# Modulation products of a decoder layer in float32, dealt over four column groups of TensorE

## What was changed

All 24 products take the raw float32 weights; the splitting of the modulation weights on ScalarE and GpSimd, the split condition and their buffers are gone. The eight slices of the contraction are dealt in turn over four groups of 32 columns: slice k writes to PSUM partitions 32(k % 4) onward, so that each group holds a partial sum of two slices. The stationary operand is widened from 9 to 32 columns (the 23 behind are the next slices' conditions, or cleared space at the end). ScalarE copies out all 128 partitions, and the two turning matmuls multiply with `fold4`, four 9 x 9 identities stacked 32 partitions apart, which adds the partial sums as well. A product whose second piece lies at the ring's start is issued as two matmuls of 128 columns in each slice. The last four products get a PSUM place each and are issued together, three before the square sum and one after it. Filler matmuls are added: four before the columns of each of the first eight products but the first, and 16 after the last four.

```diff
-        cT = keep("cT", [P, KT, NSEQ])
+        cT = keep("cT", [P, KT * NSEQ + 24])
+        fold4 = keep("fold4", [P, NSEQ])
...
-        mrow = at("mrow", [NSEQ, 2, 2 * P], Z_AT)
-        mrow2 = at("mrow2", [2 * NSEQ, 2, 2 * P], pos_sq)
-        mHi = at("mHi", [P, 2, 2, KT, P], C_AT, F32R)
-        mLo = at("mLo", [P, 2, KT, P], C_AT + 16384, F32R)
+        mrow = at("mrow", [P, 4, 2 * P], Z_AT)
+        mrow2 = at("mrow2", [P, 2, 2 * P], pos_sq)
...
+        def mod_place(m):
+
+            if m < NMA:
+                return m % 2, 0
+            if m < NMS:
+                return 4 + m % 2, 0
+            return (6, 2, 3, 0)[m - NMS], 0
...
# SyncE, load(p)
-                    elif NMA <= i < NMS:
-                        sp.wait_ge(s_mlo, 2 * (i - NMA) + u + 1)
# GpSimd, the weight stream
-                elif NMA <= i < NMS:
-                    pool.wait_ge(s_mhi, 2 * (i - NMA) + u + 1)
-                    if i > NMA:
-                        pool.wait_ge(s_modp, i)
-                    pool.tensor_tensor(mLo[:, u], raw[:, p % RAW], mHi[:, i % 2, u].bitcast(F32),
-                                       ALU.subtract).then_inc(s_mlo, 1)
# TensorE, mod_rows
-                if m >= NMS:
-                    pe.wait_ge(s_modr, m)
-                elif m >= 2:
+                if 2 <= m < NMS:
                     pe.wait_ge(s_modr, m - 1)
+                bank, c = mod_place(m)
                 for k in range(KT):
-                    last = mm(ps[0:NSEQ, mod_bank(m), 0:2 * P], cT[:, k, :], raw[:, p:p + 2, k, :], start=(k == 0), stop=(k == KT - 1))
-                last.then_inc(s_modp, 1)
-
-            def mod_rows_split(m):
-
-                pe.wait_ge(s_mlo, 2 * (m - NMA + 1))
-                pe.wait_ge(s_modr, m - 1)
-                for k in range(KT):
-                    for w in (mLo, mHi[:, m % 2]):
-                        last = mm(ps[0:2 * NSEQ, mod_bank(m), 0:2 * P], c2[:, k, :], w[:, :, k, :],
-                                  start=(k == 0 and w is mLo), stop=(k == KT - 1 and w is not mLo))
+                    g = 32 * (k % 4)
+                    for u0, n in ((0, 2),) if p + 1 < RAW else ((0, 1), (1, 1)):
+                        s = (p + u0) % RAW
+                        last = mm(ps[g:g + 32, bank, c + P * u0:c + P * (u0 + n)], cT[:, NSEQ * k:NSEQ * k + 32], raw[:, s:s + n, k, :],
+                                  start=(k < 4 and u0 == 0), stop=(k >= 4 and u0 + n == 2))
                 last.then_inc(s_modp, 1)
# TensorE, mod_columns
-                    if NMA <= m < NMS:
-                        last = mm(ps[:, bank, c + NSEQ * u:c + NSEQ * (u + 1)], mrow2[:, m % 2, u * P:(u + 1) * P], ident2[:],
-                                  start=True, stop=True)
-                    else:
-                        last = mm(ps[:, bank, c + NSEQ * u:c + NSEQ * (u + 1)], mrow[:, m % 2, u * P:(u + 1) * P],
-                                  ident[0:NSEQ, 0:NSEQ], start=True, stop=True)
+                    last = mm(ps[:, bank, c + NSEQ * u:c + NSEQ * (u + 1)], mod_tile(m)[:, u * P:(u + 1) * P], fold4[:],
+                              start=True, stop=True)
# TensorE, the opening
                 if m:
+                    keep_busy(4, ps[:, 7, 0:P])
                     mod_columns(m - 1)
# TensorE, before the query units
-            mod_rows(NMS)
+            pe.wait_ge(s_ev, U_PQ - 1)
+            for m in range(NMS, NMOD - 1):
+                mod_rows(m)
             square_sum(1)
-            mod_rows(NMS + 1)
-            mod_columns(NMS)
-            mod_rows(NMS + 2)
-            mod_columns(NMS + 1)
-            mod_rows(NMS + 3)
-            mod_columns(NMS + 2)
-            mod_columns(NMS + 3)
+            pe.wait_ge(s_ev, U_PQ)
+            mod_rows(NMOD - 1)
+            for m in range(NMS, NMOD):
+                mod_columns(m)
+            keep_busy(16, ps[:, 6, 0:P])
# ScalarE
-            def mod_hi(m):
...
-                    nc.scalar.copy(mHi[:, m % 2, u], raw[:, p % RAW]).then_inc(s_mhi, 1)
...
             mod_rows_out(NMS)
+            mod_rows_out(NMS + 1)
             rms(1)
-            mod_rows_out(NMS + 1)
+            mod_rows_out(NMS + 2)
+            mod_rows_out(NMS + 3)
             h_hi_samples(1, 0, KT)
             for k in range(KT):
                 h_hi(1, k)
-                if k == 1:
-                    mod_rows_out(NMS + 2)
-                if k == 5:
-                    mod_rows_out(NMS + 3)
# VectorE
+            nc.vector.memset(cT[:, KT * NSEQ:], 0.0).then_inc(s_cz, 1)
+            nc.vector.tensor_reduce(fold4[:], ident[:].rearrange("p (g c) -> p c g", g=4)[:, 0:NSEQ], AXX, ALU.add).then_inc(s_const, 1)
-            tt(c2[:, :, NSEQ:], cT[:], c2[:, :, 0:NSEQ].bitcast(F32), ALU.subtract).then_inc(s_c2, 1)
```

More of the change, by code:

```diff
@@ L180, in build @@
         dsel = keep("dsel", [P, NH, GR])
-        R0 = pos[0] + 64
+        R0 = pos[0] + 32
         assert R0 % 256 == 0 or R0 % 128 == 0
@@ L254, in build @@
         n0 = mix("n0", [P, NH, NB])
+        nso = mix("nso", [P, NH, NB])
         at_ = TAIL + 6 * 2176 + 256
@@ L261, in build @@
         rcol = at("rcol", [P, 2, NH + 1, NH], at_ + 1664)
-        nso = at("nso", [P, NH, NB], at_ + 1824)
         bsel = at("bsel", [8, CT, P], MIX_AT)
-        c2 = at("c2", [P, KT, 2 * NSEQ], MIX_AT + 2048, F32R)
-        ident2 = at("ident2", [2 * NSEQ, NSEQ], MIX_AT + 2048 + 576)
-        id2 = at("id2", [2 * NSEQ, NSEQ], Z_AT + 4096)
-        mrow = at("mrow", [NSEQ, 2, 2 * P], Z_AT)
-        mrow2 = at("mrow2", [2 * NSEQ, 2, 2 * P], pos_sq)
-        mHi = at("mHi", [P, 2, 2, KT, P], C_AT, F32R)
-        mLo = at("mLo", [P, 2, KT, P], C_AT + 16384, F32R)
+        mrow = at("mrow", [P, 4, 2 * P], Z_AT)
+        mrow2 = at("mrow2", [P, 2, 2 * P], pos_sq)
         sc = at("sc", [P, NST, HP, NKEY], Z_AT)
@@ L360, in build, with mod_tile @@
         y_rows = h_rows
+        def mod_place(m):
[4 more added lines that the diff above has]
+            return (6, 2, 3, 0)[m - NMS], 0
+        def mod_tile(m):
+            return mrow2[:, m % 2] if NMA <= m < NMS else mrow[:, m % 2 if m < NMA else m - NMS]
         def late_bank(n):
@@ L383, in build @@
         s_modt = sem("mod_rows_transposed")
-        s_mhi = sem("mod_weights_hi_ready")
-        s_mlo = sem("mod_weights_lo_ready")
-        s_c2 = sem("conditions_split")
+        s_cz = sem("spare_conditions_cleared")
         s_mods = sem("mod_columns_read")
@@ L509, in _ @@
         def _(sp):
-            sp.dma_start(cT[:], a["cT"]).then_inc(s_cond, 16)
+            sp.dma_start(cT[:, 0:KT * NSEQ], a["cT"].rearrange("p k s -> p (k s)")).then_inc(s_cond, 16)
             def load(p):
@@ L610, in _ @@
             pool.memset(bsel[:], 1.0)
-            pool.memset(id2[:], 0.0)
             link(pool.memset(sel[:], 0.0))
@@ L619, in _ @@
                                pattern=[[-1, P]], channel_multiplier=1)
-            for q in range(2):
-                link(pool.affine_select(out=id2[:], in_=id2[:], compare_op=ALU.not_equal, fill=1.0, base=-q * NSEQ,
-                                        pattern=[[-1, NSEQ]], channel_multiplier=1))
             pool.affine_select(out=sel[:], in_=sel[:], compare_op=ALU.not_equal, fill=1.0, base=0,
@@ L700, in unit @@
                 last.then_inc(s_pj, 1)
[L702 to L706, removed]
             def mod_rows(m):
@@ L750, in _ @@
             pe.wait_ge(s_silu, 1)
+            pe.wait_ge(s_cz, 1)
             for m in range(NMA):
@@ L753, in _ @@
                 if m == 1:
-                    pe.wait_ge(s_const, 2)
+                    pe.wait_ge(s_const, 3)
                 if m:
+                    keep_busy(4, ps[:, 7, 0:P])
                     mod_columns(m - 1)
@@ L761, in _ @@
             unit(0, 0, 0)
-            pe.wait_ge(s_c2, 1)
             for n in range(1, U_CONV):
@@ L769, in _ @@
                 if m is not None:
-                    mod_rows_split(m)
+                    mod_rows(m)
                 if n == 13:
@@ L1036, in _ @@
             act.wait_ge(s_cond, 16)
-            f(cT[:], cT[:], ACT.Silu).then_inc(s_silu, 1)
+            f(cT[:, 0:KT * NSEQ], cT[:, 0:KT * NSEQ], ACT.Silu).then_inc(s_silu, 1)
             for i in range(KT // 2):
@@ L1042, in mod_rows_out @@
                 act.wait_ge(s_modp, m + 1)
-                if m >= 2:
+                if 2 <= m < NMS:
                     act.wait_ge(s_modt, m - 1)
-                rows, n = (mrow2, 2 * NSEQ) if NMA <= m < NMS else (mrow, NSEQ)
-                b = m % 2 if m < NMA else 4 + m % 2 if m < NMS else 6
-                f(rows[:, m % 2], ps[0:n, b, 0:2 * P], ACT.Identity).then_inc(s_modr, 1)
-            def mod_hi(m):
[L1051 to L1057, removed]
-                    nc.scalar.copy(mHi[:, m % 2, u], raw[:, p % RAW]).then_inc(s_mhi, 1)
+                bank, c = mod_place(m)
+                f(mod_tile(m), ps[:, bank, c:c + 2 * P], ACT.Identity).then_inc(s_modr, 1)
             for m in range(NMA):
@@ L1077, in _ @@
```

(7 more changed lines are left out.)

## The program it belongs to

```python
mod = jax.nn.silu(c) @ w_mod[l] + b_mod[l]          # (9 rows, 1024) @ (1024, 6144)
sh1, sc1, gt1, sh2, sc2, gt2 = jnp.split(mod[:, None, :], 6, axis=-1)
h = rmsnorm(x, g_mix[l]) * (1 + sc1) + sh1
mix, ... = token_mixer(h, ..., w_in[l], ..., w_out[l])
x = x + gt1 * mix
h = rmsnorm(x, g_ffn[l]) * (1 + sc2) + sh2
x = x + gt2 * peer(h, w_pq[l], sub_keys[l], u_tab[l], v_tab[l])
```

## Baseline

| what | value |
|---|---|
| time, median of 3 runs | 1709.5 us (1708.32 to 1712.36) |
| span of the profiled execution | 1708.0 us, beside the fastest timed run's 1708.32 us |
| TensorE matmul busy | 1668.6 us (98%) |
| VectorE, ScalarE, GpSimd busy | 1184.0, 664.9, 1132.4 us |
| share of TensorE in the chain that ended last | 90% |
| matmuls of L719 (products on raw weights) in the chain | 2% |
| matmuls of L728 (split products) in the chain | 1% |
| DMA in the first slice of 42.7 us | busy 0.8 or more, 278 GB/s |

### Its profile

One profiled execution on the slowest core, in us unless ns is written; L12 is line 12 of the kernel. 1 busy time (PEld: TensorE's weight loads), 2 busy tenths in 40 slices (PEclk: granted clock), 3 DMA queues, 4 the chain that ended last, 5 costly groups with the idle time before them and its releaser, 6 DMA issues.

```text
span 1708.0 us, 27390 instructions
## 1 busy us (share of the span) xinstructions
PE 1668.6 (98%) x10625; PEld 1602.8 (94%) x10625; DVE 1184.0 (69%) x2276; ACT 664.9 (39%) x1055; POOL 1132.4 (66%) x677
## 2 busy tenths in 40 slices
PE   8999999999999999999999999999999999999997
PEld 3899878797999999999999999999999999999996
DVE  4340334645778789899888888446887888888745
ACT  2545222433334333343433443335444444444432
POOL 1677321132335889887677667778989799989952
PEclk9999999999999999999999999999999999999999
DMA  8555212134214889989999999979999999999951
GB/s 278 206 164 158 77 63 80 45 132 148 75 63 127 293 273 317 337 266 327 353 358 351 360 353 361 337 301 358 405 391 399 371 407 402 402 409 398 400 194 65
DMA packets 192706, 461.27 MB, mean 270 GB/s; under 512 B 21185, under 2 KB 99009, under 8 KB 192449
## 3 DMA queue, kind: packets, MB, share of 16 engines
q1 hardware_dynamic: 79872, 242.31, 39.9%
q0 software_dynamic: 46080, 167.79, 26.3%
q10 hardware_dynamic: 66624, 49.42, 8.7%
HBM read 407.64 MB, written 51.83 MB: 269 GB/s over the span
## 4 chain that ended last, share of the span: by engine, by line
PE 90%; DVE 6%; POOL 2%; issue 1%; DMA 1%; ACT 1%; SPq 0%; DVEq 0%; POOLq 0%
PE ps L936 58%; PE ps L699 18%; PE ps L947 5%; PE ps L719 2%; PE ps L728 1%; POOL tLo L655 1%; POOL ug L665 1%; PE ps L909 1%; DMA raw<-in_w 1%; PE ps L840 1%; PE ps L862 0%; PE ps L850 0%; PE ps L794 0%; POOL mLo L649 0%; DVE hLo L1322 0%
## 5 line engine op out<-in xcount | busy, mean ns | idle before, releaser
L655 POOL TENSOR_TENSOR tLo<-tab,tHi 128x1024 fp32r<-128x1024 f32 x256 | 624.9, 2442 | 144.8 <-ACT tHi L1187 141.8
L1187 ACT CAST tHi<-tab 128x1024 fp32r<-128x1024 f32 x256 | 267.9, 1046 | 288.1 <-PE ps L936 263.9
L936 PE MATMUL ps<-hHi,tLo 128*128 128x384 f32 x1024 | 346.6, 339 | 4.0 <-POOL tLo L655 3.3
L936 PE MATMUL ps<-actHi,tLo 128*128 128x384 f32 x1024 | 342.3, 334 | 1.6 <-POOL tLo L655 1.6
L936 PE MATMUL ps<-hHi,tHi 128*128 128x384 f32 x1024 | 342.2, 334 | 0.0
L936 PE MATMUL ps<-hLo,tHi 128*128 128x384 f32 x1024 | 342.2, 334 | 0.0
L936 PE MATMUL ps<-actLo,tHi 128*128 128x384 f32 x1024 | 342.1, 334 | 0.0
L936 PE MATMUL ps<-actHi,tHi 128*128 128x384 f32 x1024 | 342.0, 334 | 0.0
L643 POOL TENSOR_TENSOR wLo<-raw,wHi 128x1024 fp32r<-128x1024 f32 x53 | 128.3, 2421 | 290.2 <-ACT wHi L1019 290.2
L1588 DVE SCALAR_TENSOR_TENSOR ug<-ug,ps 128x1024 f32<-128x1024 f32 x160 | 190.3, 1217 | 52.4 <-DMA ug<-in_urows,eidx 47.6
L1598 DVE SCALAR_TENSOR_TENSOR ps<-ug,act_s,ps 128x1024 f32<-128x1024 f32 x158 | 202.6, 1282 | 5.4 <-DVE ps L1598 0.5
(11 more groups left out here) (357 smaller groups left out, 2488.7 us busy)
## 6 DMA issues: line engine op xcount, KB each, us to landing
tab<-in_tab SPq DMA_DIRECT2D x256, 512.0 KB, 6.6
raw<-in_w SPq DMA_DIRECT2D x101, 512.0 KB, 4.2
gate_scratch<-stage ACTq DMA_DIRECT2D x48, 512.0 KB, 6.6
gt<-gate_scratch SPq DMA_DIRECT2D x32, 768.0 KB, 6.5
gelu_scratch<-ga ACTq DMA_DIRECT2D x112, 192.0 KB, 5.8
gin<-gelu_scratch SPq DMA_DIRECT2D x112, 192.0 KB, 9.0
ug<-in_urows,eidx POOLq DMA_INDIRECT x160, 6.9
ug<-in_vrows,eidx POOLq DMA_INDIRECT x160, 7.5
```

The source lines that it names most:

```text
L655: pool.tensor_tensor(tLo[:, n % SPL], tab[:, n % TABS], tHi[:, n % SPL].bitcast(F32), ALU.subtract).then_inc(s_tlo, 1)
L936: last = mm(ps[:, bank, 0:TD], w, x[:, k, 0:TD], start=first, stop=end)
L1187: nc.scalar.copy(tHi[:, n % SPL], tab[:, n % TABS]).then_inc(s_thi, 1)
```

## Measured

Faster: a run takes 0.89% less time than it did.

| | before | after |
|---|---|---|
| time, median | 1708.91 us (1707.96 to 1712.36, 4 runs) | 1694.78 us (1690.62 to 1695.73, 4 runs) |
| ratio, 95% interval | | 0.9911 [0.9899, 0.9923] |
| span of the profiled execution | 1708.0 us | 1692.8 us |

The change is faster by 14.1 us, 0.9%. A second set of runs of the same two kernels gave 1709.59 and 1693.21 us, ratio 0.9904 [0.9888, 0.9921], 16.4 us.

A forecast was written before the change was run, and what follows sets the result against it. The prediction took TensorE, 98% busy, to bound the kernel from the first projection on. Gains of 5 us (opening), 8 us (middle twelve) and 2.5 us (last four) sum to 15.5 us, giving 1694 us, range 1682 to 1705.

The forecast's parts named there:

- the way in which the change ends slower: Whole kernel: column groups run one after another, twelve products take 3.55 us instead of 1.87, about 1742 us; chance slower 0.10.
- The opening: First eight modulation products: 1.3 us each instead of about 3.55 us, but limited by loads and VectorE's chain; 5 us gained.
- 11 MB of weights and x: Opening: these loads need most of 35 us, limiting what the 16 us saved on TensorE can bring.
- The twelve products in the middle: Twelve products between the projections: 1.3 us each instead of 1.87 us, 7 us, plus 1 us for the removed splitting.
- The 1 us counted for the splitting: Middle twelve products: the removed GpSimd and ScalarE splitting was almost hidden, so only 1 us gained.
- The last four: Last four products: done early, so VectorE paces the first query unit, which ends some 2.5 us sooner.
- Everything behind is TensorE-bound, so the sum reaches the end: Stages after the last four products: TensorE-bound, so the whole 15.5 us gained earlier arrives at the end.

## Review

### Why the prediction was right

The forecast was 1694 us (1682 to 1705); 1694.78 us was measured. The main cause is the one it named: a modulation product whose eight slices are dealt over four groups of 32 columns has four matmuls in the array at once; the trace has them start in fours, 0.22 us apart. It takes 1.00 us where the float32 product before took 3.55 us and the split one 1.87 us. With the slices put back into one group and all else as changed, the kernel took 1744.45 us, 51 us more, and the 24 products filled 89.3 us of TensorE instead of 27.3 us. The forecast had given this outcome, as the way in which the change ends slower, about 1742 us.

The Trainium skill ("TensorE: Matmul & The Clock Gate", section "Measured speedup vs the span model") has 2.38 times for three column tiles. The trace agrees in kind and goes further: 3.55 / 1.00 us, about 3.5 times, for four groups and float32.

**The opening: forecast 5 us, measured 4.2 us.** The forecast had VectorE's chain to the first h (the normed and modulated input of the projections) set this stage, with 3.47 us of waiting to lose and some 2 us of earlier start. That held. The chain began 1.8 us sooner (27.79 for 29.56 us) and its wait of 3.47 us shrank to 0.36 us, but it gave 2.1 us back: GpSimd's subtraction of the first unit's weights now lies beside the normed tiles, which took 7.48 us instead of 5.39. So the first projection matmul starts 2.8 us sooner. The other 1.4 us are clock. Before, TensorE idled 3.0 us in the middle of the first unit, and the 3.4 us behind that ran at a granted clock of 0.51 (a share of the full 2.4 GHz); after, it idled 5.4 us ahead of the unit, and the half rate fell on the unit's first half, behind which TensorE had to wait for VectorE in any case. The windows, before and after:

```profile
51.60:55.00 3.40, 3.35 (x15) 3.35 (x16) 2.56 (x5) 2.44 (x4) 0.26 (x1) 0.51 0.26 100
```

```profile
42.60:48.40 5.80, 5.77 (x24) 5.48 (x24) 5.07 (x7) 3.17 (x6) 2.37 (x1) 0.50 0.71 270
```

The forecast also let 11 MB of weights and x take most of 35 us; at the 278 GB/s of the page's first slice that is 40 us. After the change the piece behind the eight products was there at 33.97 us, and the last four of the eight began without waiting for weights.

**The twelve products in the middle: forecast 8 us, measured 12.5 us.** The term was mis-sized. The forecast priced a dealt product at 1.3 us, between 0.89 and 3.55 us, and no row stood behind the choice; a product takes 1.00 us, and its two turning matmuls lost 0.1 us more, so that the step between products fell by 0.95 us, 11.4 us for twelve. The 1 us counted for the splitting held: one step before was 9.57 us instead of 8.5, TensorE waiting for GpSimd. With these twelve alone changed the kernel took 1696.3 us, 13.3 us under the kernel before.

**The last four: forecast 2.5 us, measured 0.9 us.** The forecast took the turning of the fourth product off the path and had VectorE pace the first query unit from there. Both held: that unit starts 4.9 us sooner in its stretch, and VectorE feeds it a slice every 1.33 us. But then the second unit waits 1.10 us for the low part of its weights, whose high part ScalarE makes only after the second h. That step was missing. With the high part made before the second h the wait was gone, but it cost more: GpSimd's subtraction then stood beside VectorE's operations, one of which took 2.46 us instead of 0.43 us, and the stretch took 24.4 us instead of 23.6 us (one execution).

**"Everything behind is TensorE-bound, so the sum reaches the end": not in the profiled execution.** The forecast let its three terms arrive at the end unchanged. They make 17.6 us; another 1.5 us of the lead is clock in the trace before, which ran at a mean of 0.79 between 188 and 196 us where the trace after ran at 1.00, as these two windows show:

```profile
188.00:196.00 8.00, 8.00 (x52) 7.88 (x51) 5.20 (x15) 3.13 (x7) 0.96 (x1) 0.79 0.23 66
```

```profile
171.30:177.50 6.20, 6.20 (x51) 6.16 (x51) 5.20 (x15) 3.05 (x6) 0.95 (x1) 1.00 0.25 85
```

All six other traces take 204.0 us from the first key transposed to the first of the last four, the one before 205.5 us; with a single trace of the kernel before, whether the 1.5 us belong to the change stays open. That makes 19.1 us at the first table product; 15.2 us are left at the end. Of the lost 3.9 us, 1.6 went where the clock fell right behind a wait of 1.98 us for VectorE's first one-hot rows, and 2.2 in the second half of the tables. Of these, 1.7 went at its ninth product, where TensorE waited 1.41 us for VectorE, VectorE for ScalarE, and ScalarE for tables still to land (TensorE's timeline after, 1165 to 1176 us; then who waited for whom, us in total, times, longest, after, 1133 to 1183 us, and before, 1150 to 1200 us):

```profile
1171.18 0.45 PE L915 MATMUL ps<-actHi,tLo 128*128 128x384 f32 x1 [1.41 <-DVE actLo L1740]
```

```profile
ACT tHi L1150 <- DMA tab<-in_tab: 22.1, 7, 5.8
```

```profile
ACT tHi L1187 <- DMA tab<-in_tab: 6.8, 2, 3.8
```

A second trace of the changed kernel lost 1.6 us at the first of these places, 0.9 us at the second and 0.8 us eight products on; a kernel with the same instructions there, whose only difference was a later first subtraction on GpSimd, lost nothing and ended 18.8 us ahead, with the same wait of 1.98 us. So these losses need not come with the changed work; what decides whether they occur stays open. That the forecast met the median to a microsecond is partly luck: the middle was counted 4.5 us too small, the opening 0.8 us and the last four 1.6 us too large, and 1.5 us gained and 3.9 us lost in the stages behind stood in no term.

### What to carry to other kernels

When a product has few stationary columns (here 9) and its contraction has several slices, deal the slices over column groups, and fold the partial sums in a matmul that is there anyway: here it made full float32 cheaper (1.00 us) than the split it replaced (1.87 us), and took 58 us of work from GpSimd and 23 us from ScalarE. Count the gain stage by stage at the next engine's chain, not at the matmul's: in the opening a product became 2.55 us shorter on TensorE, and the whole stage of eight products only 4.2 us. And before moving a GpSimd tensor operation, look at what VectorE does beside it, since its cost goes along with it.

### What the runs showed of the hardware

- One GpSimd subtraction of 128 x 1024 elements (2.3 to 2.7 us) cost VectorE about 2.1 us in each of three places: eight tiles went from 5.39 to 7.48 us, an operation of 0.29 us to 2.43 us, one of 0.43 us to 2.46 us. These read two operands from SBUF. The Trainium skill, "SBUF — State Buffer", section "Who interferes with whom", says that a VectorE instruction with two SBUF inputs contends with a GpSimd instruction that reads SBUF; the traces agree, and the short operations show almost the whole of the subtraction's time as waiting. A VectorE cast that reads one operand (128 x 128, behind the second h) was slowed as well: it took 2.04 us beside a subtraction, and 0.23 us in the kernel with the second query unit's weights earlier, where none stood beside it.
- Float32 matmuls of 32 stationary columns ran four at once in four column groups and one after another in one: a four, or a single one, started every 0.22 us. A product of 16 matmuls took 1.00 us against 3.57 us, and all 24 products 27.3 us against 89.3 us.
- The same idle stretch of TensorE (1.94 to 1.98 us, at the first gate product) was followed by a granted clock of 1.00 in the trace before, in that with only the middle twelve changed and in that with the later subtraction, and by half rate in four others, the two traces of the changed kernel among them. In the changed kernel's first trace the clock was still 1.00 through the wait and fell 0.7 us behind it.
